# Paired loads of x into larger buffers, and PSUM evacuation alternating between two engines, in a streaming-encoder layer

### What is the reference?

```
def rmsnorm(x, w):
    y = x * rsqrt(mean(x * x, axis=-1, keepdims=True) + EPS)
    return y * w
...
for l in range(DEPTH):                       # DEPTH = 1
    h = rmsnorm(x, norm_mix_pre)             # x: (4, 4096, 1024) float32
    proj = h @ w_in                          # 1024 -> 8208
    ...                                      # mLSTM branch h_a, forgetting attention h_b
    y_a = h_a @ w_branch_a
    y_b = h_b @ w_branch_b
    merged = sigmoid(g_a + b_gate_a) * y_a + sigmoid(g_b + b_gate_b) * y_b
    x = x + rmsnorm(merged @ w_out, norm_mix_post)
    h = rmsnorm(x, norm_ffn_pre)
    u = causal_dwconv(h @ w_up, conv_w, conv_b)
    a, g = split(u, 2)
    x = x + rmsnorm((gelu(g) * a) @ w_down, norm_ffn_post)
return x
```

### What does the change do?

In stage A two row blocks are loaded by one 1 MB transfer into one of five buffers of two blocks, the statistics run six blocks ahead in place of four, and the copy out of PSUM is on ScalarE for even blocks and on VectorE for odd ones. In stage D2 the blocks of x also come in pairs (the first alone), into three buffers of two blocks, which now lie on bytes 68 KiB and up, where stage D1 has the mixers' outputs.

```
-        xin = [cw("xin%d" % i, [D], F32) for i in range(6)]
+        xin = [cw("xin%d" % i, [2, D], F32) for i in range(5)]
...
         def A_stats(b):
...
+            g_ = b // 2
+            xg = xin[g_ % 5]
+            if b % 2 == 0:
+                pg.add("sp", lambda e: e.dma_start(
+                    out=xg.ap, in_=x_d[g_ * 2 * P:(g_ + 1) * 2 * P, :].rearrange("(k p) d -> p k d", p=P)),
+                    writes=[xg], dma="xin%d" % (g_ % 5))
...
         def A_evac(b):
...
+            if b % 2 == 0:
+                pg.add("act", lambda e: e.activation(out=dst, in_=pv, func=AF.Copy),
+                       reads=[bank_u[b % 2]], writes=[(buf.u, b)])
+            else:
+                pg.add("dve", lambda e: e.tensor_copy(out=dst, in_=pv), reads=[bank_u[b % 2]], writes=[(buf.u, b)])
...
-        for b_ in range(4):
+        for b_ in range(6):
             A_stats(b_)
         for b in range(NB):
-            A_stats(b + 4)
+            A_stats(b + 6)
             A_scale_T(b)
             A_evac(b - 1)
...
             cw = Carver(68, 132)
...
+            xr = [cw("xr%d" % i, [2, D], F32) for i in range(3)]
...
-            xr = [cw("xr%d" % i, [D], F32) for i in range(2)]
...
+                grp = (eb + 1) // 2
+                xrg, tm = xr[grp % 3], tmpd[eb % 2]
+                kk = (eb + 1) % 2
+                if eb == 0:
+                    pg.add("sp", lambda e, xrg=xrg: e.dma_start(out=xrg.ap[:, 1, :], in_=x_d[NPRE * P:(NPRE + 1) * P, :]),
+                           writes=[xrg], dma="xr%d" % (grp % 3))
+                elif kk == 0:
+                    pg.add("sp", lambda e, xrg=xrg, eb=eb: e.dma_start(
+                        out=xrg.ap, in_=x_d[(NPRE + eb) * P:(NPRE + eb + 2) * P, :].rearrange("(k p) d -> p k d", p=P)),
+                        writes=[xrg], dma="xr%d" % (grp % 3))
```

More of the change, by code:

```diff
@@ L391, in A_stats @@
                 return
[L392 to L395, removed]
+            g_ = b // 2
[4 more added lines that the diff above has]
+                    writes=[xg], dma="xin%d" % (g_ % 5))
+            pg.add("act", lambda e: e.activation(out=jk[b % 2].ap, in_=xg.ap[:, b % 2, :], func=AF.Square,
                                                  accum_out=ssq.ap[:, b:b + 1]),
-                   reads=[xi], writes=[(ssq.u, b), jk[b % 2]])
+                   reads=[xg], writes=[(ssq.u, b), jk[b % 2]])
             rms_rstd(b, 1.0 / D)
         def A_scale_T(b):
-            xi, xsb = xin[b % 6], xs[b % 2]
+            xg, xsb = xin[(b // 2) % 5], xs[b % 2]
             pg.add("dve", lambda e: e.scalar_tensor_tensor(
-                out=xsb.ap, in0=xi.ap, scalar=rstd.ap[:, b:b + 1], in1=wpre_bc.ap, op0=ALU.mult, op1=ALU.mult),
-                reads=[xi, (rstd.u, b), wpre_bc], writes=[xsb])
+                out=xsb.ap, in0=xg.ap[:, b % 2, :], scalar=rstd.ap[:, b:b + 1], in1=wpre_bc.ap, op0=ALU.mult, op1=ALU.mult),
+                reads=[xg, (rstd.u, b), wpre_bc], writes=[xsb])
             pb = bank(b % 2).bitcast(BF16)
@@ L418, in A_evac @@
             pv = bank(b % 2).bitcast(BF16).rearrange("p (a b) -> p a b", a=KC)
-            pg.add("act", lambda e: e.activation(out=dst, in_=pv, func=AF.Copy),
-                   reads=[bank_u[b % 2]], writes=[(buf.u, b)])
+            if b % 2 == 0:
[3 more added lines that the diff above has]
+                pg.add("dve", lambda e: e.tensor_copy(out=dst, in_=pv), reads=[bank_u[b % 2]], writes=[(buf.u, b)])
             if nph >= 1:
@@ L1000, in build_program @@
                 rms_rstd(cs, 1.0 / D)
-                xrb, tm = xr[eb % 2], tmpd[eb % 2]
-                pg.add("sp", lambda e, xrb=xrb, eb=eb: e.dma_start(out=xrb.ap, in_=x_d[(NPRE + eb) * P:(NPRE + eb + 1) * P, :]),
-                       writes=[xrb], dma="xr%d" % (eb % 2))
+                grp = (eb + 1) // 2
[8 more added lines that the diff above has]
+                        writes=[xrg], dma="xr%d" % (grp % 3))
+                xrb_ap = xrg.ap[:, kk, :]
                 for hh in range(2):
@@ L1008, in build_program @@
                         reads=[bank_u[bs[hh]], (rstd.u, cs), wpost_bc], writes=[(tm.u, hh)])
-                pg.add("pool", lambda e, tm=tm, xrb=xrb, eb=eb: e.tensor_tensor(
-                    out=x1.ap[:, eb, :], in0=tm.ap, in1=xrb.ap, op=ALU.add),
-                    reads=[tm, xrb], writes=[(x1.u, eb)])
+                pg.add("pool", lambda e, tm=tm, xrb_ap=xrb_ap, eb=eb: e.tensor_tensor(
+                    out=x1.ap[:, eb, :], in0=tm.ap, in1=xrb_ap, op=ALU.add),
+                    reads=[tm, xrg], writes=[(x1.u, eb)])
             locals_ref[0] = locals()
```

### Where does the old version spend its time?

How to read it: one execution, slowest core, us unless ns; L and a number is a source line. 1 busy time by engine, 2 the same in 40 slices (tenths; PEclk the granted TensorE clock), 3 DMA queues, 4 the chain that set the end, 5 groups by cost and what they waited for, 6 DMA issues and landing times.

```text
span 2672.0 us, 40961 instructions; the slowest of 8 cores (2631.1 to 2672.0 us)
## 1 busy us (share of the span) xinstructions
PE 2043.1 (76%) x12917; PEld 1059.8 (40%) x12917; DVE 885.1 (33%) x2137; ACT 1201.2 (45%) x2327; POOL 471.1 (18%) x623
## 2 busy tenths in 40 slices
PE   2349886785588888888878876898963488979797
PEld 1314443342354464445446433344421233434343
DVE  2424335434122222122222211222221272828372
ACT  4614434443057737764673766121221362626252
POOL 2201111001000000000100001122243142424232
PEclk9969988887899999999999988899987698989899
DMA  5497311000210020202000100322047641414140
GB/s 144 131 95 95 42 17 17 1 1 11 18 13 9 1 17 1 9 3 15 5 5 1 34 1 9 84 66 64 24 103 194 186 133 60 145 48 151 55 138 36
DMA packets 109278, 145.93 MB, mean 55 GB/s; under 512 B 22476, under 2 KB 90252, under 8 KB 102028
## 3 DMA queue, kind: packets, MB, share of 16 engines
q1 hardware_dynamic: 52108, 111.28, 13.3%
q0 software_dynamic: 56960, 32.02, 11.2%
HBM read 166.91 MB, written 19.92 MB: 70 GB/s over the span
## 4 chain that ended last, share of the span: by engine, by line
PE 60%; DMA 10%; issue 9%; ACT 9%; DVE 8%; POOL 3%; DVEq 0%; ACTq 0%; SPq 0%; another core or an unknown queue 0%; POOLq 0%
PE psum L368 45%; PE psum L865 8%; PE psum L775 6%; ACT arena L852 5%; DMA arena<-w_in 5%; DMA arena<-x 2%; DMA arena<-wup_scr 2%; PE psum L351 1%; DVE arena L750 1%; POOL sb_sc L659 1%; ACT arena L358 1%; DVE arena L402 1%; POOL arena L857 1%; ACT arena L1056 1%; DVE arena L881 1%
## 5 line engine op out<-in xcount | busy, mean ns | idle before, releaser
L368 PE MATMUL psum<-arena 128*128 128x512 bf16 (+5 forms) x7948 | 1629.2, 347 | 264.9 <-DVE arena L633 72.0
L368 PEld LDWEIGHTS psum<-arena 128*128 128x128 bf16 x7948 | 741.8, 101 | 909.3 <-issue 369.5
L852 ACT ACTIVATE arena<-psum,sb_bias_all 128x512 bf16<-128x512 f32 (+1 forms) x960 | 582.3, 622 | 422.2 <-PE psum L368 389.7
L865 PE MATMUL psum<-arena 128*128 128x129 bf16 x3264 | 347.6, 223 | 146.1 <-POOL arena L857 48.6
L865 PEld LDWEIGHTS psum<-arena 128*128 128x128 bf16 x3264 | 213.7, 98 | 412.2 <-issue 392.5
L750 DVE CAST arena<-psum 128x512 bf16<-128x512 f32 (+2 forms) x176 | 114.3, 649 | 539.0 <-PE psum L775 453.7
L1129 DVE SCALAR_TENSOR_TENSOR arena<-psum,sb_cw_pp,arena 128x511 f32<-128x511 f32 x352 | 255.6, 747 | 82.6 <-POOL arena L1116 63.9
L775 PE MATMUL psum<-arena 128*128 128x512 bf16 (+2 forms) x896 | 242.7, 361 | 41.1 <-DMA arena<-w_in 25.9
L857 POOL TENSOR_TENSOR arena<-arena,sb_M_b 128x128 bf16<-128x128 bf16 x136 | 57.5, 425 | 754.4 <-ACT arena L852 752.1
L1110 ACT ACTIVATE arena<-psum,sb_cb_pp,sb_cw_pp 128x512 f32<-128x512 f32 x176 | 136.6, 777 | 29.0 <-PE psum L368 26.8
L1142 POOL TENSOR_TENSOR arena<-arena 128x512 bf16<-128x512 f32 x88 | 112.1, 1274 | 73.7 <-ACT arena L1139 53.3
(11 more groups left out here) (105 smaller groups left out, 1180.1 us busy)
## 6 DMA issues: line engine op xcount, KB each, us to landing
arena<-wup_scr SPq DMA_DIRECT2D x55, 1024.0 KB, 5.9
arena<-x SPq DMA_DIRECT2D x49, 512.0 KB, 3.5
wup_scr<-w_up POOLq DMA_DIRECT2D x22, 512.0 KB, 7.0
arena<-w_in SPq DMA_DIRECT2D x16, 512.0 KB, 16.3
out<-arena SPq DMA_DIRECT2D x16, 512.0 KB, 2.6
arena<-w_in POOLq DMA_DIRECT2D x6, 1024.0 KB, 49.1
arena<-w_down POOLq DMA_DIRECT2D x3, 1536.0 KB, 35.4
arena<-w_in POOLq DMA_DIRECT2D x16, 256.0 KB, 9.3
```

The costliest lines, as they stand in the source:

```text
L368: ins = e.matmul(out_ap, lhsT=l, rhs=r, start=(i == 0), stop=(i == n - 1))
L852: pg.add("act", lambda e, pt=pt, lgb=lgb, c0=c0, w_=w_, ti=ti, j=j, h=h: e.activation(out=pt.ap[:, c0:w_], in_=bank(lgb)[:, 0:w_ - c0], fu ...
L865: ins = e.matmul(bank(ACC[i])[:, 0:129], lhsT=pt.ap[:, i * P:(i + 1) * P], rhs=vxp.ap[:, j, hp, :], start=(j == 0), stop=(j == b0 + i))
```

### How fast was the old version?

| | before |
|---|---|
| time, median of 2 runs | 2677.82 us (2663.5 and 2692.15) |
| the profiled execution: own time, span of its slowest core | 2673.56 us, 2672.0 us |
| spans of the eight cores | 2631.1 to 2672.0 us |
| TensorE busy | 2043.1 us, 76% |
| VectorE, ScalarE, GpSimd busy | 885.1, 1201.2, 471.1 us |
| chain that ended last, by engine | PE 60%, DMA 10%, issue 9%, ACT 9%, DVE 8%, POOL 3% |
| chain, by line | DMA into the arena from x: 2% |

### Did it help?

Run time went down by 0.82%.

The changed kernel took 2645.6 us (median of 43 runs) where the kernel before took 2678.4 us (median of 42). The ratio is 0.9918, with a 95% interval of 0.9895 to 0.9940: 0.8% faster, some 22 us (16 to 28), well inside 2%. The ratio leaves runs out in which one die was disturbed; the medians do not.

What follows compares the result with a forecast made beforehand. A loop of waits was taken to bound stage A: about 8 us and 6 us saved, 5 us lost, net 9 us; with some 2 us lost in D2, 7 us less. Forecast 2670 us, range 2648 to 2692 us.

Steps and rivals of the forecast that it cites:

- a loop of waits bounds stage A, and no engine: Stage A: load of block b+4 waits for scaling of block b-2; one turn about 6.5 us for two blocks.
- a block would go from 3.25 to 2.9 us, 8 us over 24 blocks: Stage A's loop: a turn of 11.7 us would move four blocks, saving about 8 us over some 24 waiting blocks.
- The pace before: Stage A before the change: 6.5 us a turn, from a load at 62.66 to a scaling's end at 69.12; 3.25 us a block.
- The turn after: Stage A after the change: 5.9 us load, 3 us after landing, near 2.8 us step between scalings; 11.7 us for four blocks.
- The later start, 5 us lost: Stage A's first scaling: four pairs must land before it in place of five blocks, about 5 us lost.
- The end of the stage, 6 us given back: End of stage A: the last six blocks, which wait for no load, give back some 6 us more.
- Stage D2, 2 us lost: Stage D2: 2.5 MB of x, not 1 MB, run beside the output weight's load; some 2 us lost.
- The sum: Whole kernel: 9 us less in stage A, some 2 us lost in D2; 7 us less, 0.3% of the time.

### Why was the prediction right in its direction and three times too small?

**The main cause.** The gain comes from giving stage A's loads more room: ten blocks of buffers in place of six, with the statistics six blocks ahead in place of four. With these two numbers alone changed in the kernel before, single loads and all, the time fell by 26 us (ratio 0.9903, 0.9870 to 0.9936). The split of the copies between two engines, alone, changed nothing (1.0012, 0.9979 to 1.0044), and pairs of blocks in the old room made the kernel slower (1.0165, 1.0116 to 1.0214). Which of the two numbers pays was not run. The load of a block waits for the scaling as many blocks back as there are buffers, and the scaling stands behind the mean that many blocks ahead as the lead says; so the blocks that one turn moves are the room less the lead, two before and four after. By this the room is what pays, and the lead takes from it: six buffers with a lead of six would leave no turn at all, and ten with a lead of four would give six blocks a turn.

**That a loop of waits bounds stage A, and no engine: right.** Load, square, mean, scaling, and the next load into the buffer just freed took 6.5 us for two blocks in the turn that was read, and this turn is still there, 6.57 us long, when only the copies are split. After the change the scalings end 16.8 us earlier (124.3 to 107.5 us, mean of eight cores), and all that follows starts that much earlier.

**That a block would go from 3.25 to 2.9 us, 8 us over 24 blocks: the mechanism was right, the size was not.** The eight cores went from 3.47 to 2.62 us a block over the first 24 steps from scaling to scaling, 20.4 us in all. This is the step that failed, in three parts.

- The pace before was read off one turn of 6.5 us. Other turns held loads of 5 us in place of 3.5 (at 48.16 and 75.36 us on the chain of the profiled core) and took 8 us; in the mean a block took 3.47 us. That is 5 us of the gap.
- The turn after was added up as 5.9 us for a load of 1 MB, 3 us behind its landing, and 2.8 us for the step between the two scalings of a pair, with a copy on VectorE put at 1.2 us after ScalarE's 1.01. The copy took 0.69 us and the step 1.9 us (60.45 to 62.31 in the trace). The load was sized well: the median is 5.1 us over all loads, but those that the chain waits for in mid stage took 5.4 to 7.3 us. Where this turn binds, on core 1, it took 10.65 to 11.09 us and not 11.7: 2.7 us a block. That is another 5 us.
- On most cores most blocks go by another loop, below, at 2.5 us: 2 us more.

For the copy, the Trainium skill has a price: "VectorE: DVE Perf Modes", in its section on the TRN2 errata, gives 120 + FD/Accel cycles at 0.96 GHz for PSUM to SBUF. For 1024 bf16 elements with a factor of 2 that is an estimate of 658 ns, and for 512 fp32 elements with a factor of 1 the same. The trace comes near both: 686 ns for the copy, and 692 ns for the fp32 cast of 128x512 elsewhere in the kernel. A bf16 copy should have been sized from its type, not from another engine.

**A second loop, through the copy on ScalarE: missed.** On the slowest core the chain after goes through scaling, transposes, copy on ScalarE, and the square that stands behind that copy in ScalarE's list: 5.01 us for two blocks, 2.5 us each. The prediction has no such loop. That it comes so near the load's 2.7 us is chance, and the cores of the changed kernel divide between the two (2.54 to 2.71 us a block). With ten single buffers a load has a turn of about 4.7 + 3 us for four blocks, just under 2 us each, and the kernel still goes at 2.51 to 2.54 us. So more room should bring nothing to single loads, and the next bound should be the order of copy and square on ScalarE; neither was run.

**The later start, 5 us lost: right.** The first scaling came 6.3 us later (25.7 to 32.0, mean of eight cores), and 4.6 us in a second execution. It goes with the lead: with the statistics six blocks ahead the first scaling started at 30.2 to 32.0 us in five executions, with single loads and pairs alike, and with four blocks at 25.7 to 26.7 in three.

**The end of the stage, 6 us given back: too much.** The 24 steps saved 20.4 us and the start lost 6.3; for the 16.8 us in all, the last eight blocks gave back 2.7. Before, the last five scalings ran without a wait at 1.28 us each; after, the last seven did, but at 1.57 us, as the split puts copies between them. With all copies on ScalarE they went at 1.29.

**Stage D2, 2 us lost: right in the part, nothing in the sum.** The wait for the output weight grew from 12.7 to 14.0 us, and is 13.8 to 14.3 us in all kernels with the new stage, where more of x is loaded beside it, and 12.5 to 12.8 in those with the old one. The rest of the stage became about as much shorter (94.2 to 93.1 us).

**The sum.** 9 us less in stage A and 2 us more in D2 were forecast; 16.8 us less and no change were found. The interval of the time, 16 to 28 us less, has its lower end there. The forecast was 2670 us, with a range of 2648 to 2692: the median of 2645.6 us lies just below it, while the ratio of 0.9918 on the 2677.8 us that the forecast started from gives 2655.9 us, inside it. The later start and the end of the stage were off by some 5 us the other way and hid part of the 12 us that the loop was short of; and the range was 44 us wide for a gain of 7.

### What carries over to other kernels?

When a prefetched load waits for its buffer, write down the turn: the time of the load, plus what stands between its landing and the release of a buffer, divided by the blocks that a turn moves. Here these are the room less the lead, since the statistics stand ahead of the scaling in VectorE's list. Making that number four in place of two was worth 26 us, where relieving ScalarE, the busiest engine of the stage, was worth nothing. Take the turn's length from its mean over the stage and not from one turn. Then look for the next loop before counting the gain, as it may be the one that binds. And a copy given to another engine costs at once where that other engine is the bound.

### What did the runs show of the hardware that was not expected?

- More 512 KB loads in flight land later each: 3.7 us in the median with six buffers, 4.7 us with ten and no other change but the lead, in stage A. The data still came faster: the kernel before moved 157 GB/s from 14 to 125 us, and the one with ten single buffers 194 GB/s from 14 to 104 us.
- GpSimd's power on 128 values takes 0.55 us when it starts with VectorE's scaling or ahead of it, and longer when it starts after it. In the timeline of the changed kernel:

```profile
60.44 0.55 POOL L341 TENSOR_TENSOR sb_rstd<-sb_ms,sb_neghalf 128x1 f32<-128x1 f32 x1 [3.28 <-DVE sb_ms L338]
60.45 1.28 DVE L405 SCALAR_TENSOR_TENSOR arena<-arena,sb_rstd 128x1024 bf16<-128x1024 f32 x1 [0.16 <-DVE sb_ms L338]
...
62.31 1.27 DVE L405 SCALAR_TENSOR_TENSOR arena<-arena,sb_rstd 128x1024 bf16<-128x1024 f32 x1
62.54 1.45 POOL L341 TENSOR_TENSOR sb_rstd<-sb_ms,sb_neghalf 128x1 f32<-128x1 f32 x1 [1.56 <-DVE sb_ms L338]
```

  The second one starts 0.23 us into a scaling and ends 0.41 us after it. On the eight cores of the kernel before and the changed one 106 powers of stage A that have a row of their own start inside a scaling; all of them end 0.39 to 0.42 us after that scaling's end, whether they start 0.06 or 0.59 us into it, and none of the others that have their own row takes over 0.57 us. The power's mean over stage A rose from 639 to 934 ns. This lies on no bound here, since its result is used six blocks later. The Trainium skill, "SBUF — State Buffer", section "SBUF: two separate sides", says that VectorE with two SBUF inputs and GpSimd share a pair of ports under an exclusive lock, which whichever starts first holds for its whole instruction; the second pair of rows agrees with it. The other half, VectorE held by GpSimd, no row shows: the scaling that starts 0.01 us after the power takes 1.28 us, no longer than one that starts alone.
